# Turning the second half of the past keys at the head of the next turn, with every move issued by GpSimd

### Which function is being tuned?

```python
kv = rmsnorm(h, g_kv) @ w_kv                     # 576 tokens x 1024 -> keys and values, 16 heads of 64
k_all = concat([cache_k[page_table], k_new])     # 512 past keys of each of the 8 sequences
v_all = concat([cache_v[page_table], v_new])
q = rmsnorm(h, g_mix[1]) @ w_q_b

def stick_breaking(q, k, v, bias, q_offset):
    z = einsum('bqhd,bkhd->bhqk', q, k) * HD_B ** -0.5 + bias[None, :, None, None]
    mask = arange(Lk)[None, :] < (q_offset + arange(Lq))[:, None]
    u = where(mask, log_sigmoid(-z), 0.0)
    rev_excl = cumsum(u, axis=3, reverse=True) - u
    A = where(mask, exp(log_sigmoid(z) + rev_excl), 0.0)
    return einsum('bhqk,bkhd->bqhd', A, v)

h = h + o @ w_out_b                              # the projection that follows
```

### What was edited?

The third and fourth page of a sequence are turned one turn later: no longer between `queries` and `past_out_even` at the end of a turn, but the third ahead of the first mask of the next turn and the fourth behind `past_store`. The first and second page are turned ahead of `new_out`. All sixteen moves of each half are issued by GpSimd, and SyncE's seven are gone, with the semaphore that told them apart. SyncE issues the value pages first in a turn, then the stores, weights and key pages in a new order. TensorE computes the second half of the past logits ahead of the new values, and its fills are cut at other points. The high and low halves of the first attention outputs, operands of the output projection, are made in turn 6 (four on ScalarE and three on VectorE), and the parts of the projection in the last turn come in another order. In the last turn ScalarE splits the output weights behind the samples' high half, and `past_store` and `new_out` change places.

```diff
@@ -189,7 +189,6 @@
                     ("dN", [P, P], F32), ("AN", [P, P], F32), ("qnew", [P, 2, SMP], F32), ("At0", [P, 4, 512], F32)])
         At = [At0[:, 0, :], At0[:, 1, :], At0[:, 2, :], At0[:, 3, :], At1[:]]
         MOVES = [(a, b) for a in range(4) for b in range(4)]
-        SP_MOVES, POOL_MOVES = MOVES[:7], MOVES[7:]
         Kp, Vp = arena(slot1_at, [("Kp", [P, 2, DM], F32), ("Vp", [P, NPG, DM], F32)])
...
@@ -532,13 +531,6 @@
                 sp.dma_start(Kp[:, g % 2, :], cache_k[bass.ds(page, 1)].rearrange("a p h d -> p (a h d)")
                              ).then_inc(kp_landed[g % 2], 16)
 
-            def keys_moved(s, h):
-
-                sp.wait_ge(k_turned, 4 * s + 2 * h + 2)
-                wait(sp, zS_full, 2 * s + h)
-                for a, b in SP_MOVES:
-                    sp.dma_start(KT[32 * b:32 * b + 32, a], KX[32 * a:32 * a + 32, b]).then_inc(k_moved, 16)
-
             def value_pages(s):
                 for g in range(NPG):
                     page = sp.value_load(pt[0:1, bass.ds(4 * s + g, 1)], min_val=0, max_val=cache_k.shape[0] - 1)
@@ -567,22 +559,23 @@
                     sp.wait_ge(raw_landed[0], 8 * U_OB + 16)
                 sp.dma_start(wraw0[:, :, a * P:(a + 1) * P], w_ob_v[:, :, a * P:(a + 1) * P]).then_inc(raw_landed[0], 16)
 
-            def pages_and_weights(j, weights, more_pages):
-                if more_pages:
+            def pages_and_weights(j):
+                value_pages(j + 1)
+                key_store(j)
+                if j < NPAIR - 2:
+                    kv_weights(j + 2, 1)
                     key_page(j + 2, 0)
                     key_page(j + 2, 1)
-                key_store(j)
-                keys_moved(j + 1, 1)
+                else:
+                    ob_weights(1)
                 value_store(j)
-                value_pages(j + 1)
-                if weights:
-                    weights(0)
-                if more_pages:
+                if j < NPAIR - 3:
+                    kv_weights(j + 3, 0)
+                elif j == NPAIR - 3:
+                    ob_weights(0)
+                if j < NPAIR - 2:
                     key_page(j + 2, 2)
-                    keys_moved(j + 2, 0)
                     key_page(j + 2, 3)
-                if weights:
-                    weights(1)
 
             sp.wait_ge(lo_done, U_OB // 2 - 1)
             for a in range(2):
@@ -594,24 +587,17 @@
             key_page(0, 1)
             key_page(0, 2)
             key_page(0, 3)
-            keys_moved(0, 0)
             for a in range(2):
                 kv_weights(1, a)
             key_page(1, 0)
             key_page(1, 1)
             sp.wait_ge(unit_done, U_OB)
-            keys_moved(0, 1)
             value_pages(0)
-            keys_moved(1, 0)
             key_page(1, 2)
             key_page(1, 3)
-            for a in range(2):
-                kv_weights(2, a)
-            pages_and_weights(0, lambda a: kv_weights(3, a), True)
-            for j in range(1, NPAIR - 3):
-                pages_and_weights(j, lambda a: kv_weights(j + 3, a), True)
-            pages_and_weights(NPAIR - 3, ob_weights, True)
-            pages_and_weights(NPAIR - 2, None, False)
+            kv_weights(2, 0)
+            for j in range(NPAIR - 1):
+                pages_and_weights(j)
             sp.wait_ge(O_full, NSEQ)
             panel(1, U_OB // 2 + 1, columns(1, lambda q: w_ob_v[:, 4 * q:4 * q + 4, :], 256))
             key_store(NPAIR - 1)
@@ -766,8 +752,8 @@
 
                 pool.wait_ge(k_turned, 4 * s + 2 * h + 2)
                 wait(pool, zS_full, 2 * s + h)
-                for a, b in POOL_MOVES:
-                    pool.dma_start(KT[32 * b:32 * b + 32, a], KX[32 * a:32 * a + 32, b]).then_inc(k_moved_2, 16)
+                for a, b in MOVES:
+                    pool.dma_start(KT[32 * b:32 * b + 32, a], KX[32 * a:32 * a + 32, b]).then_inc(k_moved, 16)
 
             kv_low(0, 0)
             keys_moved(0, 0)
@@ -1374,6 +1360,10 @@
 
             def ob_high(m):
                 act.wait_ge(AV_free, m + 1)
+                if m < 5:
+                    act.wait_ge(AV_full, NPAIR - 1)
+                else:
+                    act.wait_ge(kv_done, 2 * NPAIR)
                 act.activation(xb_hi[:, m, 0:SEQ], attn_o[:, m, 0:SEQ], ACT.Copy).then_inc(ao_hi, 1)
 
             def k_high(j):
@@ -1475,32 +1465,30 @@
                 attn_out(j)
                 past_AT(j + 1)
                 q_new_rows(j + 1)
+                if j == NPAIR - 2:
+                    for m in range(4):
+                        ob_high(m)
                 weights_in(1)
 
             def last_pair(j):
-                act.wait_ge(kv_done, 2 * NPAIR)
-                ob_high(0)
                 k_rows(j)
-                ob_high(1)
                 gates(j, 0)
-                ob_high(2)
                 new_gates(j)
                 v_rows(j)
-                ob_high(3)
+                ob_high(4)
                 gates(j, 1)
                 at_copy(j, 0)
                 at_copy(j, 1)
                 gates(j, 2)
                 new_copies(j)
-                ob_high(4)
                 at_copy(j, 2)
                 ob_high(5)
                 at_copy(j, 3)
                 ob_high(6)
                 at_copy(j, 4)
-                wsplit(1, U_OB // 2 + 1, U_OB // 4 + 1)
                 act.wait_ge(os_sum, 2)
                 act.activation(xb_hi[:, :, SEQ:T], attn_o[:, :, SEQ:T], ACT.Copy).then_inc(os_hi, 1)
+                wsplit(1, U_OB // 2 + 1, U_OB // 4 + 1)
                 attn_out(j)
                 ob_high(NB - 1)
@@ -2485,16 +2473,15 @@
 
                 dve.wait_ge(kp_landed[g % 2], 32 * s + 16 * (g // 2) + 16)
                 if g % 2 == 0:
-                    wait(dve, k_moved, 16 * len(SP_MOVES) * (2 * s + g // 2))
-                    wait(dve, k_moved_2, 16 * len(POOL_MOVES) * (2 * s + g // 2))
+                    wait(dve, k_moved, 16 * len(MOVES) * (2 * s + g // 2))
                 dve.transpose(KX[:, :, :, g % 2, :].rearrange("p b j k -> p j b k"),
                               Kp[:, g % 2, :].rearrange("p (j b k) -> p j b k", b=4, k=32)).then_inc(k_turned, 1)
 
             dve.wait_ge(n_rs, 2 * n_norm["mix1"] + 2)
             for m in range(NB):
-                if m >= NB - 2:
-                    for g in range(2):
-                        keys_turned(0, 2 * (m - NB + 2) + g)
+                if m == NB - 2:
+                    keys_turned(0, 0)
+                    keys_turned(0, 1)
                 dve.wait_ge(unit_done, U_Q + m + 1)
                 dve.tensor_tensor(qT[:, m, :].rearrange(tok2, a=2), accv(m % 2), t2v(rstd), ALU.mult).then_inc(acc_free[m % 2], 1)
                 if m < 4:
@@ -2619,35 +2606,43 @@
                                     ZB[rows, 2 * P:3 * P].rearrange("p (j c) -> p j c", c=2 * NEW)[:, :, hh * NEW:(hh + 1) * NEW]
                                     ).then_inc(fin_free, 1)
 
+            def ob_low(m):
+                dve.wait_ge(ao_hi, m + 1)
+                dve.tensor_tensor(xb_lo[:, m, 0:SEQ], attn_o[:, m, 0:SEQ], xb_hi[:, m, 0:SEQ].bitcast(F32), ALU.subtract
+                                  ).then_inc(x_ready, 1)
+
             def pair(j, first, more):
+                if not first:
+                    keys_turned(j + 1, 2)
                 mask(j, 0)
                 if not first:
                     past_store(j)
+                    keys_turned(j + 1, 3)
                 products(j, 0, 0)
                 new_rows(j)
                 new_mask(j)
                 products(j, 0, 1)
                 weights(j, 0, 0)
+                mask(j, 1)
+                weights(j, 0, 1)
+                new_products(j)
                 if first:
                     past_out_even(0)
                     past_out_odd(0)
-                mask(j, 1)
-                weights(j, 0, 1)
+                products(j, 1, 0)
+                mask(j, 2)
                 if first:
                     past_store(0)
                     keys_turned(1, 2)
                     keys_turned(1, 3)
-                new_products(j)
-                products(j, 1, 0)
-                mask(j, 2)
                 products(j, 1, 1)
                 kv_copy(j + 1, 0)
                 weights(j, 1, 0)
                 weights(j, 1, 1)
-                new_out(j)
                 if more:
                     keys_turned(j + 2, 0)
                     keys_turned(j + 2, 1)
+                new_out(j)
                 for hh in range(2):
                     products(j, 2, hh)
                 for hh in range(2):
@@ -2658,27 +2653,20 @@
                 q_low(j + 1)
                 if more:
                     queries(j + 2)
-                    keys_turned(j + 2, 2)
-                    keys_turned(j + 2, 3)
+                else:
+                    for m in range(3):
+                        ob_low(m)
                 past_out_even(j + 1)
                 past_out_odd(j + 1)
                 kv_copy(j + 1, 1)
 
```

(42 more changed lines are left out.)

### What did one profiled run look like?

One profiled execution on the slowest core, in us unless ns is written; L12 is line 12 of the kernel. 1 busy time (PEld: TensorE's weight loads), 2 busy tenths in 40 slices (PEclk: granted clock), 3 DMA queues, 4 the chain that ended last, 5 costly groups with the idle time before them and its releaser, 6 DMA issues.

```text
span 1519.3 us, 32621 instructions
## 1 busy us (share of the span) xinstructions
PE 1452.0 (96%) x12792; PEld 1374.2 (90%) x12792; DVE 1143.2 (75%) x1847; ACT 763.9 (50%) x1168; POOL 391.8 (26%) x451
## 2 busy tenths in 40 slices
PE   8999999999999999999998788888899999999998
PEld 8999999989999999999996667776699999999998
DVE  7866666668898989889726566666678989898753
ACT  6544444426654636455513345544556546364543
POOL 3000000002322322323154433443243223232221
PEclk9999999999999999999998899999999999999999
DMA  5133333223787786877457877775247777777721
GB/s 189 57 86 87 86 86 86 86 87 93 154 171 170 167 173 147 174 167 151 120 133 232 236 219 235 237 234 164 72 105 153 162 178 157 169 161 163 170 84 63
DMA packets 247702, 222.63 MB, mean 147 GB/s; under 512 B 12364, under 2 KB 228500, under 8 KB 247572
## 3 DMA queue, kind: packets, MB, share of 16 engines
q1 hardware_dynamic: 156722, 154.69, 33.4%
q0 software_dynamic: 72768, 56.64, 22.1%
q10 hardware_dynamic: 18082, 9.48, 2.3%
HBM read 192.19 MB, written 11.80 MB: 134 GB/s over the span
## 4 chain that ended last, share of the span: by engine, by line
PE 77%; DVE 8%; DMA 4%; issue 4%; ACT 3%; SPq 3%; POOL 1%; DVEq 0%; ACTq 0%
PE acc L2821 21%; PE acc L3145 17%; PE pMO L3145 12%; PE pL L3145 12%; DMA KT<-KX 3%; PE acc L3245 3%; SPq L540 2%; PE pL L2942 1%; DVE pg L2583 1%; DVE KX L2490 1%; DMA wraw<-in_w_up_dram 1%; PE acc L3082 1%; PE acc L3337 1%; PE pMO L3011 1%; PE acc L3502 1%
## 5 line engine op out<-in xcount | busy, mean ns | idle before, releaser
L677 POOL TENSOR_TENSOR wlo<-wraw,whi 128x512 fp32r<-128x512 f32 x40 | 56.1, 1433 | 453.5 <-ACT whi L806 453.5
L2821 PE MATMUL acc<-xa_hi,whi 128*128 128x288 f32 x544 | 125.0, 311 | 0.6 <-issue 0.6
L892 ACT ACTIVATE hi<-wraw 128x1024 fp32r<-128x1024 f32 x60 | 63.7, 1062 | 112.9 <-DVE wraw L2007 112.9
L2821 PE MATMUL acc<-xa_hi,wlo 128*128 128x288 f32 x544 | 116.4, 295 | 0.0
L2821 PE MATMUL acc<-xa_lo,whi 128*128 128x288 f32 x544 | 116.1, 295 | 0.0
L3145 PE MATMUL acc<-X_hi,hi 128*128 128x288 f32 x384 | 113.4, 295 | 0.2
L3145 PE MATMUL acc<-X_lo,hi 128*128 128x288 f32 x384 | 113.3, 295 | 0.0
L875 ACT ACTIVATE hi<-wraw 128x1024 fp32r<-128x1024 f32 x60 | 63.7, 1061 | 98.6 <-PE acc L3145 98.3
L3145 PE MATMUL acc<-X_hi,lo 128*128 128x288 f32 x384 | 113.2, 295 | 0.0
L2022 DVE TENSOR_TENSOR lo<-wraw,hi 128x1024 fp32r<-128x1024 f32 x60 | 73.4, 1223 | 40.4 <-ACT hi L875 40.2
L3145 PE MATMUL acc<-H_hi,hi 128*128 128x288 f32 x336 | 99.3, 296 | 1.3 <-DVE lo L2028 1.3
(11 more groups left out here) (512 smaller groups left out, 5013.2 us busy)
## 6 DMA issues: line engine op xcount, KB each, us to landing
wraw<-in_w_up_dram SPq DMA_DIRECT2D x64, 512.0 KB, 7.0
wraw<-in_w_down_dram SPq DMA_DIRECT2D x64, 512.0 KB, 6.5
Kp<-in_cache_k_dram SPq DMA_DIRECT2D x32, 512.0 KB, 5.4
Vp<-in_cache_v_dram SPq DMA_DIRECT2D x32, 512.0 KB, 5.0
wraw<-in_w_in_a_dram SPq DMA_DIRECT2D x30, 512.0 KB, 5.0
KT<-KX POOLq DMA_DIRECT2D x144, 64.0 KB, 2.8
wraw<-in_w_up_dram POOLq DMA_DIRECT2D x32, 256.0 KB, 5.1
S_even<-in_w_up_dram POOLq DMA_DIRECT2D x32, 256.0 KB, 7.5
```

Of the source, the lines that this page charges most:

```text
L677: ins = pool.tensor_tensor(wlo[s][:, k:k + 2, :], wraw[s][:, k:k + 2, :], whi[s][:, k:k + 2, :].bitcast(F32), ALU.subtract)
L892: act.activation(blocks4(hi31), by_depth(G % 2)[:, 0], ACT.Copy).then_inc(piece_hi, 1)
L2821: last = pe.matmul(acc[a][:, hf, 0:HALF], w[s][:, k, a * P:(a + 1) * P], x[k][:, hf * HALF:(hf + 1) * HALF], start=(k == 0 and n == 0), st ...
```

### What were the times without the change?

| | us |
|---|---|
| device time, median of three runs (1513.20 to 1514.81) | 1513.22 |
| device time of the profiled execution | 1521.05 |
| its span | 1519.3 |
| TensorE busy | 1452.0 (96%) |
| VectorE busy | 1143.2 (75%) |
| ScalarE busy | 763.9 (50%) |
| GpSimd busy | 391.8 (26%) |
| values copied out of the projection (line 2525), once a turn, at | 898.92, 933.43, 968.09, 1002.11, 1039.24 |

### What was predicted before the run?

TensorE was taken to set the pace inside a turn, except at its head. Saving 4.8 us, less 0.3 and 1.3, gave 3.2 us a turn, 16 over five; plus 2, minus 1, it predicted 1496 us, range 1486 to 1509.

### Faster or slower?

Run time went up by 0.76%.

The changed kernel takes 1526.22 us (median of five runs, 1523.93 to 1528.24) against 1513.78 us (1513.20 to 1519.30) for the kernel before in the same rounds: a ratio of 1.0076, with a 95% interval of 1.0054 to 1.0098. It is slower by about 12 us. The profiled executions stand closer, 1523.93 us against 1521.05 us: that of before was longer than all its timed runs, that of after the shortest of its five, so the traces are read for where the time goes inside a turn and not for the total.

The account below looks back on a forecast made before the run.

Parts of the forecast that it names:

- The hole at the head: Head of a turn: TensorE's 3.6 us wait for the past output goes; with the slow fill, 4.8 us a turn.
- The slow fill: Matmul pairs behind TensorE's wait at the head run slower, 0.69 us instead of 0.42 us; removing this saves 1.2 us.
- VectorE at the head: Next head: 2.4 us of added turning fits VectorE's 2.90 us idle time; 0.3 us allowed for reaching TensorE.
- The issue: Mid-turn: GpSimd issues sixteen moves in 7.9 us, not nine in 4.43 us, beginning about 4.3 us into the turn.
- TensorE's arrival at the second logits: Within a turn: without its hole, TensorE comes to the second past logits at about 13.7 us.
- The landing: After GpSimd's issue: moves land 2.8 us later, so the second half of the keys is there at about 15.0 us.
- The sum: Whole kernel: net 3.2 us a turn, 16 us over five, with the last turn 18 us, less 1 us for value pages.
- The new wait: Before the second past logits: TensorE waits about 1.3 us a turn for the keys.
- the strongest way to the other side: In a turn: two rounds of moves become the pacing loop; landings of 7 us, turn 36 us, kernel 1520 us.
- Its second round: In that slow-case loop, after the second logits: another 7.9 us of issue and 7 us of landing.
- The last turn: Output projection: it waited 3.4 us for low parts; beginning them a turn earlier saves perhaps 2 us.

### Why was the prediction wrong?

The prediction was 1496 us, faster, with 1486 to 1509 us as its range. The kernel took 1526.22 us and was slower than before (1513.78 us).

**The main cause.** Sixteen moves of past keys, 64 KB each, are issued in a row by GpSimd, and the last of them lands too late for the second half of the past logits. TensorE waits 26.2 us for them in five turns, and a turn takes 35.4 us. With the issuing alone put back, seven moves on SyncE beside nine on GpSimd, and everything else as changed, that wait is 2.8 us, a turn takes 29.4 us and the kernel 1494.76 us. With four and twelve it takes 1517.18 us. In the kernel before, sixteen on GpSimd alone cost 16 us (1530.91 us against 1514.61 us). So the change is a gain of 20 us from the later turning and the new orders, and a loss of 31 us from the issuing. From GpSimd's first move to the logits 14.1 us pass with sixteen and 9.6 us with nine (means): 3.4 us of the difference are the longer issue, and 1.1 us are the landing of the last move, 6.2 us against 5.1 us. Where SyncE has its seven moves, it issues the key pages behind them, 1 to 2 us after GpSimd's last move, and not beside the moves. How much of the 31 us comes from the length of the issue itself, and how much from these later pages, stays open.

**The hole at the head.** The prediction said that TensorE's wait of 3.6 us a turn for the past output, and the slower fill behind it, would go. The wait went: the transpose of the output follows with no idle time. The slow fill was worth more than the 1.2 us that the prediction gave it. From the transpose of the output to the first product with the new queries, the same instructions took 5.0 to 5.8 us in five turns of the kernel before and take 2.85 us in the changed one: 2.5 us a turn, with 0.4 to 0.5 us of it a wait for the values' copy. So the hole cost 6.1 us a turn and not 4.8 us. The kernel with the issuing put back shows the gain when little takes it: 29.4 us a turn against 34.7 us before, at a granted clock of 1.00 in all seven stretches of 20 us from 860 to 1000 us, where the changed kernel has stretches at 0.83. The mechanism was right and its size too small.

**VectorE at the head.** It said that 2.4 us of turning at the next head would fit into VectorE's idle time. With the issuing put back TensorE waited 2.4 us for the attention weights that VectorE makes, in four waits between 860 and 1010 us, 0.6 us each. The kernel before had as much, 3.2 us in five such waits, and the changed kernel none between 860 and 1050 us. So nothing of the turning is seen to reach TensorE; the 0.3 us allowed for it is not shown.

**The issue.** It put sixteen moves at 7.9 us, beginning 4.3 us into the turn. They took 7.84 to 7.92 us and began 4.7 us after the values' copy. It put TensorE's arrival at the second logits at 13.7 us into the turn; the traces show 13.6 us (it had no more work at 915.07, the copy being at 901.5). Right, but for the start of the moves, 0.4 us late.

**The landing: the step that failed.** The sum let the sixteen moves land 2.8 us after their issue. That was the median of GpSimd's nine moves over both halves of the turn in the old order, and the sum needs the last move of sixteen in the new one. In turns 1 to 5 the last landed 6.2 to 6.4 us after its issue (issued until 949.35, logits at 955.55). The new wait is 5.2 us a turn and not 1.3 us: 3.4 us by the landing, 0.4 us by the later start and 0.1 us by the earlier arrival of TensorE.

The median of 2.8 us mixed two sorts. Here are the moves of one first half and one second half in the kernel before (953 to 969 and 1007 to 1021 us), then of one first half and one second half in the changed kernel (957 to 973 and 941 to 956 us), with size and median us to landing:

```profile
KT<-KX POOLq DMA_DIRECT2D x9, 64.0 KB, 5.2
KT<-KX POOLq DMA_DIRECT2D x9, 64.0 KB, 2.6
KT<-KX POOLq DMA_DIRECT2D x16, 64.0 KB, 3.1
KT<-KX POOLq DMA_DIRECT2D x16, 64.0 KB, 6.7
```

The two late rows are those with the most loads about them. Counted from 8 us ahead of the first move to the issue of the last, SyncE issued 3 MB of pages and weights about the first half of the kernel before and 1.5 MB about its second. In the changed kernel it is 1.5 MB about the first half and 3.5 MB about the second, the one that TensorE waits for: four value pages just ahead of the moves, weights and two key pages beside them. The DMA engines' busy share there was 0.99 (941 to 950 us). The time of the loads counts too. In turn 6, with the value pages ahead of the moves and no key pages, the last of the sixteen landed 2.8 us after its issue (1054.95, logits at 1057.71); with the value pages put behind, so that they were issued from 1057.36 beside the end of the moves, it landed 6.4 us after (1060.43, logits at 1066.87). With all sixteen on SyncE, which issued no load until they were out, it landed after 1.4 to 1.7 us. So the loads issued about the moves are the likely reason for their late landing; no run took loads away, and which of them cost what stays open. The first place of the value pages is not the cause: put behind, they left the wait at 27.2 us in five turns.

The prediction named this danger as the strongest way to the other side: landings of 7 us, a turn of 36 us and a kernel of 1520 us. Landing and turn came close (6.2 to 6.4 us and 35.4 us). Its second round did not bind, as TensorE did not wait for the moves of the first half. The prediction gave this danger too little weight.

**What was left out: the new hole's own slow stretch.** The prediction charged the lower clock to the old hole and none to the new one. Behind the wait of 5.26 us the sixteen matmuls of the past logits took 1.94 us, not 1.07 us, the next products 0.80 us where the kernel with the issuing put back took 0.49 us, and the transposes of the weights 0.92 us and not 0.60 us: 1.5 us given back in this turn, up to 2.8 us in others, and 2.1 us in the mean of the five. The granted clock over stretches of 20 us says the same, 0.83 against 1.00. With seven and nine, behind waits of 0.4 to 1.1 us, no such slow rows follow.

**The sum again.** With 6.1 us saved, 5.2 us and 2.1 us lost, a turn is 1.2 us longer by these terms. The traces show 35.4 us against 34.7 us before (the mean of four turns, without one of 37.1 us in which GpSimd stood still), 0.7 us. Five turns of either, and 2.6 us of a later first copy of the values (821.4 us against 818.8 us), make 6 or 9 us; the timed difference is 12 us. Which turns of the other timed runs hold the rest stays open: only the shortest of the five is there as a trace.

**The last turn.** The prediction had the low parts of the attention outputs begun a turn earlier save 2 us. That was not seen: TensorE's wait for low parts there was 5.8 us, against 3.4 us before. Nor can it be seen in the total, 449.3 us from the last values' copy to the end against 450.1 us.

The Trainium skill's page "DMA: Bandwidth & Descriptors", section "Issuing engines are not separate DMA queues", says that transfers issued from several engines share the same DMA engines and that issuing them concurrently saves only the sequencer's time, "which is usually small relative to the DMA itself". This case agrees that issue time is saved, 4.4 us against 7.9 us, but here it isn't small: the last landing takes 6.2 us, and the kernel with the issue shared took 31 us less. The Trainium skill's page "Perfetto Trace Analysis", section "DMA Optimizations", says that balancing transfers across the engines that can issue them may help where making descriptors is the bottleneck. This case agrees: shared seven and nine the kernel took 1494.76 us, with all sixteen on GpSimd 1526.22 us.

### What carries over to other kernels?

When a change fills a hole on the leading engine, every other supply of that engine must arrive earlier by the length of the hole: list them, and price a row of transfers as the issue of all of them on its engine plus the landing of the last one in the new traffic. A median over the whole kernel can mix two sorts of the same transfer, as here 2.6 us with few loads about them and 5.2 us with many; take it from the stretch that looks like the new one. Freeing one queue by giving a row of transfers to another is no gain if something waits for the whole row; split such a row over two issuers. And a hole moved from one place to another can take its slow clock along, 2.1 us a turn here.

### What did the runs show of the hardware that was not expected?

- GpSimd issued a 64 KB move between partitions in 0.49 us (7.84 us for sixteen) and SyncE in 0.63 us (10.1 us for sixteen): the hardware queue's issuer is the slower one for these transfers.
- GpSimd stood for 6 to 8 us once, for nothing the profile shows, in the attention of seven of the eight traces (all but that with no moves on GpSimd), ahead of its moves or in the middle of them: 8.27 us in the kernel before, 6.63 us in the changed one, 8.03 us with twelve. Where it fell into a row of moves the kernel lost by it: a turn of 37.1 us before against 34.7 us in the others, one of 37.2 us with twelve against 33.4 to 34.5 us, and with nine, where 6.45 us fell into turn 6, that turn took 34.6 us and TensorE waited 4.7 us in it. No run isolates its cause.
- The same 64 KB move landed after a median of 2.2 to 2.7 us in five second halves of the kernel before, with 1.5 MB of loads or less issued in the 8 us ahead and none beside it, and after 5.2 to 6.5 us in four first halves, with 3 MB about it.
